# Moving the masked K Gram product with V behind the first level of a blocked triangular inverse

**Trace summary.** The page is one execution under the profiler, slowest core; times in us unless marked ns, Lnnn a source line. Parts: engine busy times, 40 slices in busy tenths (PEclk is TensorE's granted clock), DMA queues, the critical chain, the costliest instruction groups (busy, mean ns, idle before and its releaser), DMA issues.

```text
span 3428.7 us, 78520 instructions
## 1 busy us (share of the span) xinstructions
PE 3226.2 (94%) x33764; PEld 2536.4 (74%) x33764; DVE 1506.5 (44%) x2822; ACT 1179.3 (34%) x2499; POOL 826.5 (24%) x518
## 2 busy tenths in 40 slices
PE   7999999999999998999999889999999988989998
PEld 5777777777777787888888666666666666768886
DVE  4446464554354662200044464656564356430033
ACT  4433333433343424311112353343432345342222
POOL 2211111101122232122323221111111233434453
PEclk9999999999999999999999999999999999999999
DMA  5434343344355342122112233323243243523322
GB/s 209 137 98 115 108 129 119 94 125 134 114 173 178 129 165 82 37 66 63 61 50 66 74 108 102 100 75 103 72 116 102 89 131 104 200 73 93 96 92 74
DMA packets 246697, 364.90 MB, mean 106 GB/s; under 512 B 154096, under 2 KB 155376, under 8 KB 245888
## 3 DMA queue, kind: packets, MB, share of 16 engines
q1 hardware_dynamic: 226976, 294.57, 28.5%
q10 hardware_dynamic: 14976, 35.66, 2.7%
q0 software_dynamic: 4448, 30.31, 2.5%
HBM read 291.27 MB, written 69.21 MB: 105 GB/s over the span
## 4 chain that ended last, share of the span: by engine, by line
PE 78%; DVE 7%; issue 3%; ACT 3%; DMA 2%; DVEq 2%; SPq 1%; POOLq 1%; POOL 0%; PEld 0%; ACTq 0%; PEldq 0%
PE banks L279 21%; PE banks L280 18%; PE banks L281 18%; PE banks L1613 2%; PE banks L1624 2%; PE banks L982 2%; PE banks L392 1%; PE banks L1581 1%; PE banks L1637 1%; PE banks L1616 1%; PE banks L1010 1%; DMA slot<-in_w_mix 1%; PE banks L1978 1%; POOLq L2350 1%; DVE arena L594 1%
## 5 line engine op out<-in xcount | busy, mean ns | idle before, releaser
L281 PE MATMUL banks<-hx_rounded,slot_rounded 128*128 128x512 f32 (+1 forms) x1624 | 571.9, 352 | 0.0
L864 POOL TENSOR_TENSOR slot_rounded<-slot,branch_weights_high 128x512 fp32r<-128x512 f32 x188 | 245.2, 1326 | 1349.0 <-ACT branch_weights_high L859 1347.7
L279 PE MATMUL banks<-hx_high,weight_parts 128*128 128x512 f32 (+1 forms) x1512 | 537.7, 356 | 10.9 <-DVE hx_low L542 10.4
L279 PE MATMUL banks<-hx_rounded,branch_weights_high 128*128 128x512 f32 (+1 forms) x1280 | 511.1, 399 | 31.7 <-DVE arena L1325 10.7
L280 PE MATMUL banks<-hx_low,weight_parts 128*128 128x512 f32 (+1 forms) x1512 | 537.6, 356 | 0.0
L281 PE MATMUL banks<-hx_high,weight_parts 128*128 128x512 f32 (+1 forms) x1512 | 535.7, 354 | 0.0
L280 PE MATMUL banks<-resid_rounded,branch_weights_high 128*128 128x512 f32 (+1 forms) x1280 | 449.2, 351 | 0.0
L281 PEld LDWEIGHTS banks<-hx_rounded,slot_rounded 128*128 128x128 f32 x1624 | 309.0, 190 | 43.7
L279 PEld LDWEIGHTS banks<-hx_high,weight_parts 128*128 128x128 f32 x1512 | 286.6, 190 | 54.4 <-issue 13.6
L279 PEld LDWEIGHTS banks<-hx_rounded,branch_weights_high 128*128 128x128 f32 x1280 | 242.7, 190 | 110.7 <-issue 59.7
L281 PEld LDWEIGHTS banks<-hx_high,weight_parts 128*128 128x128 f32 x1512 | 286.0, 189 | 41.2
(11 more groups left out here) (262 smaller groups left out, 5869.7 us busy)
## 6 DMA issues: line engine op xcount, KB each, us to landing
slot<-in_w_mix SPq DMA_DIRECT2D x120, 512.0 KB, 4.1
slot<-in_w_ffn_in SPq DMA_DIRECT2D x88, 512.0 KB, 3.5
arena<-chunk_inputs SPq DMA_DIRECT2D x48, 640.0 KB, 4.2
arena<-in_w_ada SPq DMA_DIRECT2D x50, 512.0 KB, 4.5
slot<-in_w_ffn_out SPq DMA_DIRECT2D x44, 512.0 KB, 3.5
slot<-in_w_ada SPq DMA_DIRECT2D x40, 512.0 KB, 3.9
chunk_inputs<-arena SPq DMA_DIRECT2D x80, 256.0 KB, 3.9
arena<-side_projections POOLq DMA_DIRECT2D x16, 1152.0 KB, 6.5
```

The lines of the kernel that those rows point to most:

```text
L279: first = nc.tensor.matmul(out, w_hi, x_hi, start=start, stop=False)
L281: return first, nc.tensor.matmul(out, w_lo, x_hi, start=False, stop=stop)
L864: last = nc.gpsimd.tensor_tensor(slots_r[g % 3][:, half], slots[g % 3][:, half], weights_high(g)[:, half], ALU.subtract)
```

**Timings so far.**

| | before |
|---|---|
| time, median of 3 runs | 3436.86 us (3433.54 to 3439.82) |
| profiled execution, its own time | 3430.51 us |
| span of the profiled execution | 3428.7 us |
| TensorE matmuls busy | 3226.2 us (94%) |
| TensorE weight loads busy | 2536.4 us (74%) |
| VectorE busy | 1506.5 us (44%) |
| ScalarE busy | 1179.3 us (34%) |
| GpSimd busy | 826.5 us (24%) |
| mean granted TensorE clock | 0.985 |
| TensorE in the chain that ended last | 78% |

**Task.**

```python
def step(S, inp):
    r, w, k, v, a, b = inp
    sa = jnp.einsum('dbhij,dbhj->dbhi', S, a)
    S = S * w[..., None, :] + sa[..., :, None] * b[..., None, :] + v[..., :, None] * k[..., None, :]
    y = jnp.einsum('dbhij,dbhj->dbhi', S, r) if emit else None
    return S, y
```

**Change tried.** The four matmuls of the chunk product of each chunk leave the visit that begins level 1, where they stood ahead of the level, and go into the visit that begins level 2, each chunk's ahead of that chunk's own step. The steps on TensorE are renumbered to suit: the two of level 1 become steps 3 and 4, the product with the first step of level 2 steps 5 and 6. The wait for the masked Gram matrix goes, as the later wait for VectorE's second step covers it. On ScalarE the copy of the product, which stood after `between(0)`, now stands after `between(2)`.

```diff
             fill(0)
-            for j in range(2):
-                on_act(j, 1)
-                on_dve(j, 1)
-                for h in range(2):
-                    for d in range(2):
-                        rows = lanes(1 - d)
-                        last = nc.tensor.matmul(C[j][lanes(d), h * HD:(h + 1) * HD], UU[j][rows, U_K, h], QV[j][rows, d, h], start=True, stop=True)
-                step(j, last, 3)
             for m in range(1, 6):
                 for j in range(2):
+                    if m == 2:
+                        on_act(j, 1)
+                        for h in range(2):
+                            for d in range(2):
+                                rows = lanes(1 - d)
+                                last = nc.tensor.matmul(C[j][lanes(d), h * HD:(h + 1) * HD], UU[j][rows, U_K, h], QV[j][rows, d, h], start=True, stop=True)
+                        step(j, last, 5)
                     on_dve(j, 2 * m)
...
-                    step(j, last, 2 * m + 2)
+                    step(j, last, 2 * m + 2 - (m == 1))
...
-                    step(j, last, 2 * m + 3)
+                    step(j, last, 2 * m + 3 - (m == 1))
...
-            between(0)
+            for i in range(3):
+                between(i)
             for j in range(2):
-                on_pe(j, 3)
+                on_pe(j, 5)
                 nc.scalar.activation(WR[j][:, :, 1, :], C[j][:, 0:P].rearrange("p (h j) -> p h j", h=2), ACT.Copy).then_inc(blk_act[j].sem, 1)
-            for i in range(1, 11):
+            for i in range(3, 11):
                 between(i)
...
-                    on_pe(j, 2 * m + 2)
+                    on_pe(j, 2 * m + 2 - (m == 1))
...
-                    on_pe(j, 2 * m + 3)
+                    on_pe(j, 2 * m + 3 - (m == 1))
```

**Predicted.** The prediction took TensorE, busy in 94% of the span, to bound the kernel. It summed 3436.9 us + 4 us of lost cover - 3 us of won cover to about 3438 us, range 3430 to 3446.

**Effect.** Change in run time: +0.35%.

The change makes the kernel slower: 3448.36 us median (3444.76 to 3453.28) against 3437.15 us for the kernel before (3433.54 to 3441.48), each of 7 runs. The ratio is 1.0035, with a 95% interval of 1.0025 to 1.0044, which is 8.6 to 15.1 us. That is 2.4 us above the top of the forecast range.

The account below looks back on a forecast made before the run.

Parts of the forecast that it names:

- the work itself costs the same in either place: On TensorE, work moved between visits costs the same; only operand readiness can change; product about 0.47 us per block.
- the lost cover: Ahead of level 1, waiting for line 1743: up to 0.47 us per block, 3.8 to 12.7 us, taken as 4 us.
- the term for won cover: Ahead of level 2, waiting for line 1759: a quarter of the waits, 1.6 and 4.4 us, taken as 3 us.
- strongest way to slower: Filler ahead of level 1 ends with line 1743 in 27 cases: 12.7 us lost, 1.6 won, 3448 us; slower 0.20.
- its changed order: ScalarE no longer stops for the product before the next two gaps: may save some TensorE waits, or cost in the third.

**Why the prediction was wrong.**

- **The main cause.** VectorE needs 1.9 us per chunk (2599.51 to 2601.40 us in one block, from the start of one chunk's masks to the next one's) for the masks and the first estimate of the inverse. In 22 of the 48 blocks it finishes that estimate after TensorE's filler ahead of level 1 does. The chunk product was work that TensorE could do in that time, the cover of this wait. With it gone TensorE stands idle: the matmuls' wait for the first estimate rose from 1.4 us in 8 blocks to 15.6 us in 22, and the time by 11.2 us. Moving the product behind level 1, in the same visit and with ScalarE's copy in its old place, gave 3449.4 us, as slow as the change (3448.36 us). Computing it in both places brought the wait back to 1.4 us.
- **Right: the work itself costs the same in either place.** The prediction said that only the readiness of operands could change. In one block the visits of levels 1 and 2 took 1.47 us together before and after. Over all 48 blocks a second copy of the product at level 2 cost 18.5 us (interval 16 to 26 us), or 22.1 us with the 3.6 us of waits that it shortened: 0.46 us per block, against 0.47 us in front of level 1.
- **Wrong: the number of blocks that lose their cover.** The prediction took 4 us for the lost cover, and 11.4 us were measured. It charged 0.47 us for each of the 8 blocks in which the matmuls already waited for the first estimate. That price was right: these eight lost 4.1 us. But 14 other blocks, which it put at nothing, lost 7.3 us. The eight are the blocks in which the product was too short as cover. The blocks in which it was just long enough show no matmul wait at all, and they lost as well: of the 22 waits after, 12 are 0.47 to 0.65 us long, and in 11 of these blocks the matmuls had not waited before. Another 8 are 1.08 or 1.09 us; in seven of them 0.5 us of the product's time and the two old waits (0.35 to 0.41 us for the masks and 0.17 us for the estimate) have run together. The last two are 0.17 us. The waits of weight loads were the better sign: a weight load that waits while the product still runs marks a block whose cover is about to run out. They came in 19 blocks, the eight among them, and each of the 19 is among the 22.
- **Nearly right: the term for won cover, 3 us taken.** At the later steps 3.6 us of waits went (1.0 us before the first steps of the levels after the first, 2.6 us before their second steps). At the second step of level 1 1.3 us came, which the product in that visit would have covered: with the product behind level 1 that wait was 0.2 us, against 2.3 us with the change. The balance is 2.3 us.
- **The sum.** 11.4 - 2.3 = 9.1 us of idle time, against the measured 11.2 us with an interval of 8.6 to 15.1 us. The remaining 2 us are not settled, but the clock may hold them: at the same mean granted clock of 0.983, six executions of the kernel before span 3432.7 to 3437.4 us and two of the kernel after 3443.0 and 3445.1 us, only some 8 us apart. What lowered the clock is not shown.
- **Luck: 3448 us.** The prediction's strongest way to slower gave 3448 us, and that was measured, but not by its reasoning. It added 8 matmul waits and 19 weight-load waits to 27 cases of 0.47 us. The 8 and the 19 overlap: there are 19 blocks, 19 x 0.47 = 8.9 us, and with its 1.6 us of gain that would have been about 3444 us.
- **ScalarE.** The prediction left open whether its changed order helps or costs. With the copy alone moved the kernel took 3435.84 us against 3437.91 us, ratio 0.9998: nothing that could be measured.

The Trainium skill's page "Perfetto Trace Analysis" (section "Optimization Strategy") advises to find the gaps on the most contended engine and the instruction that ends them, and to make that dependency start sooner or finish faster. The trace agrees on where to look: TensorE is busy in 94% of the span, and the first estimate (line 1743) ends 15.6 us of its gaps. In those blocks it is the finish of that line, not the place of the product, that sets the start of level 1.

**What to carry to other kernels.**

Work that stands in front of a wait, in the same engine's program, can be cover for that wait. Before it is moved, compare the producer's finish with the end of what would then stand in front of the wait, block by block; a short recorded wait, or none, does not mean that there is slack, since the work to be moved may be what hides it. A gain at the new place is bounded by the waits recorded there (here 6.2 us at the first steps of levels 2 to 5 and 3.2 us at the second steps of levels 2 to 4), while the loss at the old place is bounded by the whole length of the moved work in every block where the producer is late.

**What the hardware showed that was not expected.**

Small matmuls on different quarters of the array start interleaved, as the trace records them. In the program all of the product's matmuls of a chunk stand ahead of that chunk's matmuls of level 2; these are their starts in one visit of the kernel after:

```profile
627.82 0.27 PE L1607 MATMUL banks<-arena 64*64 64x64 f32 x2
627.85 0.27 PE L1612 MATMUL banks<-arena 64*64 64x64 f32 x2
627.92 0.23 PE L1607 MATMUL banks<-arena 64*64 64x64 f32 x2
627.95 0.23 PE L1612 MATMUL banks<-arena 64*64 64x64 f32 x2
```

The product (line 1607) uses two 64x64 quarters, and the first matmuls of the level (line 1612) the other two. The Trainium skill's page "TensorE: Matmul & The Clock Gate" (section "Step-by-step: what each phase is for") says that matmuls stay in program order and that only weight loads are pulled ahead; the starts recorded at 627.85 (level) and 627.92 us (product) stand the other way round here, so the measurement differs from the page. It did not change the balance: the two visits of levels 1 and 2 together take 1.47 us before (0.85 and 0.62) and 1.47 us after (0.39 and 1.08), each from its first small matmul to the next projection matmul.
